# The combination of two expert outputs: the second choice's rows added by the transfer for four of five token tiles

**Profile.** How to read it: one execution, slowest core, us unless ns; L and a number is a source line. 1 busy time by engine, 2 the same in 40 slices (tenths; PEclk the granted TensorE clock), 3 DMA queues, 4 the chain that set the end, 5 groups by cost and what they waited for, 6 DMA issues and landing times.

```text
span 1700.8 us, 33929 instructions
## 1 busy us (share of the span) xinstructions
PE 1484.6 (87%) x14698; PEld 1053.0 (62%) x14698; DVE 747.9 (44%) x1435; ACT 503.1 (30%) x1113; POOL 174.0 (10%) x249
## 2 busy tenths in 40 slices
PE   3999678989999988658989998989989998999891
PEld 2556357774458877535767767767755445787680
DVE  1365866742431111163666665655645335111114
ACT  2203323441311111064455454454531111111110
POOL 2100020010011111201100110110100000211111
PEclk9999678999989999968999999989999998999996
DMA  9513765513379996362012012021013316799755
GB/s 349 189 52 136 239 232 170 192 53 126 120 252 332 336 315 242 111 223 68 25 43 60 21 45 59 22 57 57 9 54 147 100 74 211 244 341 341 262 174 222
DMA packets 166325, 268.10 MB, mean 158 GB/s; under 512 B 7440, under 2 KB 106960, under 8 KB 165664
## 3 DMA queue, kind: packets, MB, share of 16 engines
q1 hardware_dynamic: 151008, 211.53, 37.0%
q0 software_dynamic: 15168, 54.40, 8.8%
HBM read 237.93 MB, written 27.98 MB: 156 GB/s over the span
## 4 chain that ended last, share of the span: by engine, by line
PE 51%; issue 23%; DVE 10%; DMA 5%; ACT 4%; POOLq 4%; DVEq 2%; POOL 1%; SPq 1%; ACTq 0%; PEldq 0%
PE psum L1849 8%; PE psum L814 7%; PE psum L550 4%; POOLq L1391 3%; PE psum L1911 3%; DMA arena<-in_w_mod 3%; PE psum L847 2%; PE psum L309 2%; PE psum L1861 2%; PE psum L2408 2%; PE psum L470 2%; PE psum L826 2%; PE psum L1455 1%; DMA ring<-in_w_mod 1%; PE psum L837 1%
## 5 line engine op out<-in xcount | busy, mean ns | idle before, releaser
L1849 PE MATMUL psum<-hT,ring 128*128 128x384 f32 (+1 forms) x768 | 249.0, 450 | 0.4 <-ACTq L210 0.4
L1849 PEld LDWEIGHTS psum<-hT,ring 128*128 128x128 f32 x768 | 134.1, 193 | 36.9 <-issue 2.7
L1455 PEld LDWEIGHTS psum<-arena,ring 128*128 128x128 f32 x1152 | 131.1, 192 | 11.2 <-issue 9.1
L1455 PE MATMUL psum<-arena,ring 128*128 128x128 f32 x1152 | 131.9, 275 | 3.6 <-DVE arena L1489 3.6
L682 DVE SCALAR_TENSOR_TENSOR arena<-arena,params_sb 128x655 f32<-128x655 f32 x120 | 106.1, 911 | 4.8
L1521 DVE TENSOR_TENSOR arena<-arena,psum 128x256 f32<-128x256 f32 x34 | 14.3, 421 | 197.9 <-PE psum L1455 197.9
L1911 PEld LDWEIGHTS psum<-arena 32*32 32x32 f32 x5120 | 54.0, 107 | 60.5 <-issue 30.8
L1911 PE MATMUL psum<-arena 32*32 32x32 f32 x5120 | 62.9, 197 | 26.8 <-issue 16.3
L1524 DVE TENSOR_SCALAR arena<-psum,small 128x512 f32<-128x512 f32 x34 | 25.5, 751 | 129.7 <-PE psum L1466 72.1
L1489 ACT COPY arena<-psum 128x512 f32<-128x512 f32 x34 | 19.9, 586 | 173.7 <-PE psum L1447 173.7
L550 PE MATMUL psum<-hT,ring 128*128 128x512 f32 (+1 forms) x256 | 70.3, 435 | 0.7 <-ACT modN L421 0.7
(11 more groups left out here) (431 smaller groups left out, 2573.6 us busy)
## 6 DMA issues: line engine op xcount, KB each, us to landing
ring<-in_w_mod SPq DMA_DIRECT2D x24, 1024.0 KB, 5.3
ring<-in_m_w_gate SPq DMA_DIRECT2D x18, 1024.0 KB, 6.6
ring<-in_m_w_up SPq DMA_DIRECT2D x18, 1024.0 KB, 10.5
ring<-in_m_w_down SPq DMA_DIRECT2D x18, 1024.0 KB, 9.3
arena<-in_w_mod SPq DMA_DIRECT2D x16, 1024.0 KB, 5.3
modN<-in_m_w_down SPq DMA_DIRECT2D x16, 1024.0 KB, 9.6
ring<-in_c_w_in SPq DMA_DIRECT2D x24, 512.0 KB, 6.1
arena<-y2d SPq DMA_DIRECT2D x20, 512.0 KB, 7.3
```

The source lines that it names most:

```text
L1455: m = pe.matmul(bank((2, 4)[half] + (1, 3)[half] * q, P, f * P), gu_slot[s][:, c0:c0 + P], xgT[:, q, k, :], start=(k == 0), stop=(k == KC ...
L1849: m = pe.matmul(bank(un % 2, w), ring[:, s, c0k:c0k + P], hT[:, k, o:o + w], start=(k == 0), stop=(k == KC - 1))
```

**Old kernel.**

| | before |
|---|---|
| median of 3 runs (lowest to highest) | 1699.02 us (1692.18 to 1706.82) |
| profiled execution, its own time | 1702.58 us |
| its span | 1700.8 us |
| busy: TensorE matmuls | 1484.6 us (87%) |
| busy: VectorE | 747.9 us (44%) |
| busy: ScalarE | 503.1 us (30%) |
| busy: GpSimd | 174.0 us (10%) |
| DMA, moved over the span | 268.10 MB, mean 158 GB/s |
| VectorE share of the chain of waits that ended last | 10% |

**Task.**

```python
def hier_moe(h, w_gr, b_gr, w_er, b_er, w_gate, w_up, w_down):
    ...
    _, e_idx = lax.top_k(e_logits_g + e_bias_g, TOP_K)
    e_w = jnp.take_along_axis(e_prob, e_idx, -1)
    e_w = e_w / jnp.sum(e_w, -1, keepdims=True) * g_gate
    expert = g_idx * EXPERTS_PER_GROUP + e_idx
    combine = jnp.sum(jax.nn.one_hot(expert, N_EXPERTS, dtype=F32) * e_w[..., None], 1)
    hid = jax.nn.silu(jnp.einsum('td,edf->tef', t, w_gate)) * jnp.einsum('td,edf->tef', t, w_up)
    out = jnp.einsum('tef,efd->td', hid * combine[..., None].astype(hid.dtype), w_down)
    return out.reshape(b, l, d)

def reference(...):
    for layer in range(DEPTH):
        ...
        xp = xp + mod_p[5] * hier_moe(modulate(rms_norm(xp, g_norm2[layer]), mod_p[3], mod_p[4]), *mo)
        xs = xs + mod_s[5] * hier_moe(modulate(rms_norm(xs, g_norm2[layer]), mod_s[3], mod_s[4]), *mo)
    return (xp, xs, ...)
```

**Change tried.** For tile 0 all stays as it was but for the buffer that holds the sum (`y1` in place of `y2`). For tiles 1 to 4 SyncE loads only the first choice's rows. GpSimd waits until a tile's rows have landed, then issues a transfer that reads the second choice's rows from `y2d` and adds them onto `y1` in SBUF; VectorE waits for that transfer's own semaphore, and multiplies by the gate and adds to the residual. The four semaphores of these transfers share those of an earlier phase (the table `again`).

```diff
+                 "cb_sum1": ("moe0_x1", 64), "cb_sum2": ("moe0_x2", 64), "cb_sum3": ("moe0_x3", 64), "cb_sum4": ("moe0_scattered2", 80),
...
         def comb_sp(sp, l):
             for who in WHO:
                 sp.wait_ge(S(f"{who}_phase_done"), phase_no[f"moe{l}"])
-            for t in range(NT):
+            sp.dma_start(y1[:, 0, :], y2d[0:P, :]).then_inc(S("cb_y0"), 16)
+            sp.dma_start(y2[:, 0, :], y2d[T:T + P, :]).then_inc(S("cb_y0"), 16)
+            for t in range(1, NT):
                 sp.dma_start(y1[:, t, :], y2d[t * P:(t + 1) * P, :]).then_inc(S(f"cb_y{t}"), 16)
-                sp.dma_start(y2[:, t, :], y2d[T + t * P:T + (t + 1) * P, :]).then_inc(S(f"cb_y{t}"), 16)
+
+        def comb_pool(pool, l):
+            for t in range(1, NT):
+                count_wait(pool, f"cb_y{t}", 16 * (l + 1))
+                pool.dma_start(y1[:, t, :], y2d[T + t * P:T + (t + 1) * P, :], accum_op=ALU.add).then_inc(S(f"cb_sum{t}"), 16)
 
         def comb_add(dve, l, t):
-            count_wait(dve, f"cb_y{t}", 32 * (l + 1))
-            dve.tensor_tensor(y2[:, t, :], y2[:, t, :], y1[:, t, :], ALU.add)
-            dve.drain()
-            dve.tensor_tensor(y2[:, t, :], y2[:, t, :], modG[:, cond_of(t), :], ALU.mult)
-            dve.drain()
-            dve.tensor_tensor(X[:, t, :], X[:, t, :], y2[:, t, :], ALU.add).then_inc(S("cb_used"), 1)
+            if t > 0:
+                count_wait(dve, f"cb_sum{t}", 16 * (l + 1))
+            else:
+                count_wait(dve, "cb_y0", 32 * (l + 1))
+                dve.tensor_tensor(y1[:, t, :], y1[:, t, :], y2[:, t, :], ALU.add)
+                dve.drain()
+            dve.tensor_tensor(y1[:, t, :], y1[:, t, :], modG[:, cond_of(t), :], ALU.mult)
+            dve.drain()
+            dve.tensor_tensor(X[:, t, :], X[:, t, :], y1[:, t, :], ALU.add).then_inc(S("cb_used"), 1)
...
         def comb0_pool(pool):
+            comb_pool(pool, 0)
             barrier(pool, "pool", "norm1a")
...
             moe_pool(pool, 1)
+            comb_pool(pool, 1)
             arrive(pool, "pool")
```

**Estimate beforehand.** VectorE was taken to set the pace in both stretches, with ScalarE close behind in layer 0. Layer 1's -1 and layer 0's +3 make +2 us on 1699, plus 1 us for late additions: 1702 us, range 1693 to 1713.

**Outcome.** Slower: a run takes 0.55% more time than it did.

| | before | after |
|---|---|---|
| median of 11 runs (lowest to highest) | 1701.82 us (1692.18 to 1708.49) | 1712.69 us (1704.51 to 1718.05) |
| ratio to before, 95% interval | 1 | 1.0055 (1.0035 to 1.0075) |
| profiled execution, its span | 1700.8 us | 1710.8 us |
| layer 0: first load of the combination to first matmul of the heads | 45.61 us | 52.97 us |
| layer 1: first load of the combination to the end of the span | 26.75 us | 28.61 us |

The kernel became slower by 0.55%, 9.4 us (6.0 to 12.8 by the interval). The two stretches that the change touches are longer by 7.36 and 1.86 us, 9.2 us together.

A forecast was written before the change was run, and what follows sets the result against it.

The forecast's parts named there:

- one of its two parts: Layer 1's combination, forecast at -1 us; the other part was layer 0's combination, at +3 us.
- What bounds the stretch: VectorE sets the pace behind both mixture-of-experts phases; in layer 0 ScalarE leaves about 0.3 us of slack a tile.
- the term of the late sums: Layer 1: idle VectorE before tile 1, then four tiles, about 1 us earlier; plus 1 us in the total for late additions.
- 3 us of idle VectorE ahead of tile 1: Layer 1: tile 0 ends near 1682.8, tile 1's sum lands near 1686, so VectorE waits 3 us.
- the case that had been held the less likely: Layer 1: additions land slower than 2.6 us apart, so the end comes up to 3 us later.
- the estimate of 5 to 6 us: Layer 1: time for tile 1's sum after its first load lands near 1680.2, giving a sum near 1686.
- tile 1's delay: Layer 0: tile 1's residual waits for its sum while head weights share the DMA engines, some 4 us later.
- 1 us won back by the shorter pitch: Layer 0: ScalarE's tile pitch falls from 4.64 to some 4.3 us, winning back 1 us, net +3 us.
- Contention with the head weights: Layer 0: head weights share the DMA engines with the sums; counted within tile 1's some 4 us, not sized separately.
- The way to a clearly slower end: Both layers: adding transfers one behind the other, four of 9.6 us filling 38 us per layer, near 1740 us; over 1% slower 0.08.

**Why the prediction held, and why it was low.**

The forecast was 3 us more than before (1702 us, range 1693 to 1713, 0.89 for within 1%). Measured were 9.4 us more (ratio 1.0055, interval 1.0035 to 1.0075; median 1712.69 us), within 1% and just inside the range. It lies inside by the width of the range: the rise was three times the forecast one, and one of its two parts was forecast with the wrong sign.

**The main cause.** A sum that VectorE could begin as soon as two independent loads had landed became a chain of two transfers, load and then adding transfer, and the second moves data at half the rate. Three kernels show the parts. With VectorE's adding pass simply left out, and both loads kept, the kernel took 7.8 us less than before (3.1 to 12.6): this is the gain that the change was after. With the transfers in their new order, but overwriting in place of adding, it took 2.2 us more than before (2.9 less to 7.2 more), so the second hop eats that gain. With the addition in the transfer it took 9.4 us more (6.0 to 12.8). The traces show the same ladder with less noise, if layer 0 is cut where ScalarE begins to square the last tile: behind that point TensorE's last transposes and twelve products that nothing reads follow, and their time goes with TensorE's clock.

| us | layer 0: first load to the last tile's square | from there to the heads' first matmul (mean granted clock) | layer 1: first load to the end |
|---|---|---|---|
| before | 26.63 | 18.98 (0.77) | 26.75 |
| adding pass left out | 25.33 | 17.20 (0.90) | 22.83 |
| second transfer overwrites | 29.93 | 17.19 (0.90) | 25.96 |
| second transfer adds: the change | 31.60 | 21.37 (0.67) | 28.61 |
| the change, a second execution | 31.34 | 17.72 (0.79) | 29.32 |
| the change, head weights held back until the sums are there | 29.27 | 21.18 (0.67) | 29.05 |

By the first and third columns the passes were worth 5.2 us, the second hop costs 7.7 and the addition 4.3 to 4.8 on top, in all 6.8 and 7.3 us more than before in the two executions of the change. The rest of the measured 9.4 us is in the middle column's clock or in the noise of the stages around; the interval of the time reaches down to 6.0.

**What bounds the stretch: right.** The prediction took VectorE's three passes of 1.22 to 1.23 us a tile as the pace of layer 1, and ScalarE with some 0.3 us of slack a tile as what would hold layer 0. Without the adding pass VectorE's tiles came 2.44 us apart in layer 1 in place of 3.74. In layer 0 ScalarE's pitch fell from 4.64 to 4.19 us after the change, with no gap left on it.

**Layer 1: the term of the late sums was mis-sized.** Foreseen were 3 us of idle VectorE ahead of tile 1 and then tiles 2.5 to 2.6 us apart, 1 us earlier in all, or up to 3 us later if the additions came slower than that. VectorE was idle for 4.23 us, the tiles came 3.22 us apart, and the end is 1.86 us later (1.86 to 3.00 in the five traces with adding transfers): the case that had been held the less likely, for which the sum held 1 us. The wait for the first sum itself fits the estimate of 5 to 6 us (5.65 from issue to use; 5.87 with an overwriting transfer). Two other things were off: GpSimd issued it 7.36 us after the first load where some 6 had been foreseen, and the spacing had been priced from plain transfers. While sums were in flight, the DMA engines were fully busy and moved 203 to 214 GB/s; with the same transfers overwriting they moved 377 in layer 0 (728 to 739 us) and 415 in layer 1. At 210 GB/s 512 KB take 2.5 us, and the stores of finished tiles share the engines, so 2.6 us a tile could not be held. The Trainium skill, in "Collectives: The Full Stack", "The bandwidth ceiling: the fold count and why AG ≠ RS ≠ AR", says of an adding step between cores that its cost is not the addition but that it needs two source reads where a copy needs one, and measures about half the rate. This case's trace agrees with the half (210 against 415 GB/s); that the second read is what fills the engines here, no run shows.

**Layer 0: tile 1's delay was set too low, and the clock was no term of the sum.** Foreseen were 4 us of delay for tile 1 and 1 us won back by the shorter pitch, 3 us net. Tile 1 was 5.80 us late, and the pitch won back 0.83 us from tile 1 to tile 4 (13.29 against 14.12 us between ScalarE's squares): 5.0 us net at the last tile's square, and 4.7 in the second execution. 4.15 us of tile 1's delay were there with overwriting transfers too (its addition to the residual 15.40 us after the first load, against 11.25 before), so most of it is the second hop. Contention with the head weights, which the prediction named, is the smaller part: with them held back tile 1 came 2.3 us sooner, a gain that the kernel's time is too noisy to show (8.2 us over the kernel before, 2.2 to 14.0).

The rest of this stretch went with TensorE's clock. In the first trace after the change the granted clock was 0.50 (1.2 GHz) from 749 to 761 us, and the twelve products behind the tiles took 8.26 us; before the change and in the second execution they took 5.40 us at a granted clock of 1.00. So up to 3.65 us come and go between executions of one kernel. Whether the low clock comes more often after the change stays open. In the four traces without adding transfers in layer 0 the twelve products took 5.40 us each time; in the four with them 8.26, 8.08, 6.89 (with extra products put in to keep TensorE busy) and 5.40. That hints that the new spacing brings the low clock, but four against four is too few. With the extra products the kernel's time did not fall in a way that can be told (9.0 us over the kernel before, 3.4 to 14.5).

**The way to a clearly slower end** that the prediction named was transfers one behind the other, 9.6 us each, for 1740 us. They did take long from issue to landing (5.6 to 12.9 us), but they overlap: sums came 3.22 us apart in layer 1, a third of that. A long time to landing in a full queue is not the spacing.

**What to carry to other kernels.**

A pass that sets the pace is worth removing only if what replaces it is ready as early as the operands were: here the passes were worth 5.2 us in the traces, a transfer that had to wait for another transfer took all of it back and 2.5 us more, and the halved DMA rate cost 4.3 to 4.8 us on top. Price an adding transfer by the bytes at the rate that it was measured to have (here half the plain one), and its start by the landing of what it adds to; with both operands loaded already, a 1.22 us pass was the cheaper addition here. Where a profile shows a loss in several pieces, look at a second execution of the same kernel before a lower clock is booked as a cost of the change, and compare the parts that the clock does not touch.

**What the runs showed of the hardware that was not expected.**

- DMA engines at full busy share moved about half as much while adding transfers were in flight: 214 GB/s beside head weights, 210 beside output stores, and 203 with the sums alone. They moved 391 GB/s with plain loads of the same rows followed by head weights, 415 with overwriting transfers and output stores, and 377 with overwriting transfers beside head weights.
- GpSimd's issue of an adding transfer took 0.88 us in the median, that of the same transfer without the addition 0.54 us.
- In this thinly used stretch TensorE's clock differed from execution to execution of one kernel: the same twelve products ran 8.26 us in one and 5.40 us in the other. With 13.33 us of added products ahead of the tiles it rose to 2.4 GHz (granted clock 1.00); it was at 1.2 GHz (0.50) for the first transposes, after 5.5 us without a product.
